# One decoder layer on one core: sixteen of the twenty up-weight block sums move from accumulating transfers to VectorE

### What is the reference?

```python
def swiglu(x, wg, wu, wd):
    return (jax.nn.silu(x @ wg) * (x @ wu)) @ wd

x = layer_norm(DN_ALPHA * x + 0.5 * swiglu(x, wg_l[0], wu_l[0], wd_l[0]), g_l[0], b_l[0])
y, ks, vs, cs = token_mixer(x, attend, conv_prev, w_in_l, conv_w_l, w_out_l)
x = layer_norm(DN_ALPHA * x + y, g_l[1], b_l[1])
x = layer_norm(DN_ALPHA * x + 0.5 * swiglu(x, wg_l[1], wu_l[1], wd_l[1]), g_l[2], b_l[2])
```

### What was edited?

Pairs 0 and 1 of each feed-forward keep the accumulating transfers. For pairs 2 to 9 VectorE adds block 22 into block 21 itself, a tensor_tensor of 128 x 1024 float32, placed directly ahead of s2; it waits for both blocks and counts up a new semaphore, `s1_by_dve`, on which s2 and the high part of step 3 then wait. POOL's loops over `second_row_sum` end after two pairs.

```diff
+        def own_sum(j):
+            return j >= 2
+
+        def own_sums(f, j):
+
+            return (N_PAIRS - 2) * f + j - 1
...
                 elif s == 3:
-                    act.wait_ge(s1_summed[j % 2], 32 * ((N_PAIRS * f + j) // 2 + 1))
+                    if own_sum(j):
+                        act.wait_ge(s1_by_dve, own_sums(f, j))
+                    else:
+                        act.wait_ge(s1_summed[j], 32 * (f + 1))
...
                 if i == 2:
-                    dve.wait_ge(s1_summed[j % 2], 32 * (q // 2 + 1))
+                    if own_sum(j):
+                        dve.wait_ge(s1_by_dve, own_sums(f, j))
+                    else:
+                        dve.wait_ge(s1_summed[j], 32 * (f + 1))
...
                 _, f, j, s = UNITS[n]
+                if s == 2 and own_sum(j):
+                    n0 = pair_unit(f, j)
+                    for b in ("21", "22"):
+                        dve.wait_ge(weights_in[RAW[n0, b]], ARRIVED[n0, b])
+                    nc.vector.tensor_tensor(raw((n0, "21"), 1), raw((n0, "21"), 1), raw((n0, "22"), 1), ALU.add
+                                            ).then_inc(s1_by_dve, 1)
                 if s == 2 and j:
                     block_sum(f, j, 2)
                     block_sum(f, j, 0)
...
-            for j in range(N_PAIRS):
+            for j in range(2):
                 second_row_sum(0, j)
...
-            for j in range(N_PAIRS):
+            for j in range(2):
                 second_row_sum(1, j)
```

More of the change, by code:

```diff
@@ L463, in build @@
         s1_summed = [sem(f"s1_summed{i}") for i in range(2)]
+        s1_by_dve = sem("s1_by_dve")
         p1_copied = sem("p1_copied")
@@ L2587, in second_row_sum @@
                     nc.gpsimd.dma_start(raw(key, QT)[:, k:k + 2, :], w[:, QT + k:QT + k + 2, (2 + 2 * j) * P:(4 + 2 * j) * P],
-                                        accum_op=ALU.add).then_inc(s1_summed[j % 2], 16)
+                                        accum_op=ALU.add).then_inc(s1_summed[j], 16)
             for n in POOL_LO:
                 weight_lo(n)
-            for j in range(N_PAIRS):
+            for j in range(2):
                 second_row_sum(0, j)
```

### What did one profiled run look like?

How to read it: one execution, slowest core, us unless ns; L and a number is a source line. 1 busy time by engine, 2 the same in 40 slices (tenths; PEclk the granted TensorE clock), 3 DMA queues, 4 the chain that set the end, 5 groups by cost and what they waited for, 6 DMA issues and landing times.

```text
span 995.3 us, 18041 instructions
## 1 busy us (share of the span) xinstructions
PE 976.2 (98%) x7491; PEld 954.0 (96%) x7491; DVE 656.1 (66%) x931; ACT 461.9 (46%) x745; POOL 113.3 (11%) x116
## 2 busy tenths in 40 slices
PE   8999999999999999999999999999999999999995
PEld 7999999999999999998888999999999999999995
DVE  4898642567776468736664688998634587784457
ACT  4574521255545234546564466664521345653231
POOL 1100000101100000115324001000000000000003
PEclk9999999999999999999999999999999999999998
DMA  9646356444435344361121456264453444435402
GB/s 240 156 119 167 125 101 156 99 122 116 110 96 173 103 121 91 114 190 44 43 84 44 140 150 196 41 177 101 138 146 66 100 105 115 127 123 191 135 20 90
DMA packets 142989, 118.90 MB, mean 119 GB/s; under 512 B 13863, under 2 KB 140619, under 8 KB 142893
## 3 DMA queue, kind: packets, MB, share of 16 engines
q1 hardware_dynamic: 130756, 105.51, 35.7%
q0 software_dynamic: 10880, 10.49, 7.6%
q10 hardware_dynamic: 1272, 1.77, 1.4%
HBM read 113.74 MB, written 5.02 MB: 119 GB/s over the span
## 4 chain that ended last, share of the span: by engine, by line
PE 88%; DVE 7%; ACT 2%; issue 2%; DMA 1%; SPq 0%; DVEq 0%; ACTq 0%
PE banks L1118 38%; PE banks L1132 26%; PE banks L922 18%; DVE w_lo L1922 2%; PE banks L1308 1%; PE banks L1352 1%; PE banks L1354 1%; DMA x_rows<-in_x_prompt 1%; DVE more_lo L1922 1%; DVE t_raw L1968 1%; DVE w_sum L1914 0%; DVE w_raw L1914 0%; PE banks L1326 0%; PE banks L976 0%; ACT more_hi L1447 0%
## 5 line engine op out<-in xcount | busy, mean ns | idle before, releaser
L1132 PE MATMUL banks<-h_hi,w_hi 128*128 128x280 f32 (+3 forms) x480 | 139.4, 290 | 0.0
L1132 PE MATMUL banks<-h_hi,w_lo 128*128 128x280 f32 (+3 forms) x480 | 139.1, 290 | 0.0
L1132 PE MATMUL banks<-h_lo,w_hi 128*128 128x280 f32 (+3 forms) x480 | 138.9, 289 | 0.0
L922 PE MATMUL banks<-x_hi,w_hi 128*128 128x280 f32 (+2 forms) x416 | 126.4, 304 | 3.3 <-DVE w_lo L2328 1.5
L922 PE MATMUL banks<-x_lo,w_hi 128*128 128x280 f32 (+2 forms) x416 | 120.1, 289 | 0.0
L922 PE MATMUL banks<-x_hi,w_lo 128*128 128x280 f32 (+2 forms) x416 | 120.0, 288 | 0.0
L1118 PE MATMUL banks<-x_hi,w_hi 128*128 128x280 f32 (+1 forms) x400 | 116.4, 291 | 0.8 <-DVE x_res L2112 0.4
L1118 PE MATMUL banks<-x_hi,w_lo 128*128 128x280 f32 (+1 forms) x400 | 116.2, 291 | 0.0
L1118 PE MATMUL banks<-x_lo,w_hi 128*128 128x280 f32 (+1 forms) x400 | 115.9, 290 | 0.0
L1894 DVE TENSOR_TENSOR w_lo<-w_raw,w_hi 128x1024 fp32r<-128x1024 f32 (+1 forms) x64 | 76.5, 1196 | 55.6 <-ACT w_hi L1431 55.0
L1118 PE MATMUL banks<-t_hi,w_hi 128*128 128x280 f32 (+1 forms) x336 | 97.7, 291 | 0.5 <-ACT silu_g L1527 0.5
(11 more groups left out here) (237 smaller groups left out, 2642.5 us busy)
## 6 DMA issues: line engine op xcount, KB each, us to landing
w_raw<-in_ffn_w_down SPq DMA_DIRECT2D x30, 512.0 KB, 4.4
more_raw<-in_ffn_w_down SPq DMA_DIRECT2D x28, 512.0 KB, 4.1
w_raw<-in_ffn_w_gate SPq DMA_DIRECT2D x23, 512.0 KB, 4.1
w_raw<-in_ffn_w_up SPq DMA_DIRECT2D x23, 512.0 KB, 5.2
more_raw<-in_ffn_w_up SPq DMA_DIRECT2D x20, 512.0 KB, 5.2
more_raw<-in_ffn_w_gate SPq DMA_DIRECT2D x20, 512.0 KB, 4.1
w_raw<-in_w_in SPq DMA_DIRECT2D x14, 512.0 KB, 4.3
more_raw<-in_ffn_w_up POOLq DMA_DIRECT2D x20, 256.0 KB, 4.6
```

The lines of the kernel that those rows point to most:

```text
L922: mm = nc.tensor.matmul(out[:, 0:n], w[:, t, :], x(k), start=(k == ends[0] and w is hi and x is rhs_hi), stop=(k == ends[1] and w is lo))
L1132: mm = nc.tensor.matmul(out, w[:, k - k0, c * P:(c + 1) * P], h[:, k, at], start=(k == 0 and w is hi and h is h_hi), stop=(ku == KU - 1 an ...
```

### What were the times without the change?

| | |
|---|---|
| time, median of 3 (range) | 996.09 us (996.06 to 997.67) |
| the profiled execution | 997.05 us, span 995.3 us, mean TensorE clock 0.996 |
| TensorE matmul busy | 976.2 us, 98% of the span, 7491 matmuls |
| VectorE busy | 656.1 us, 66% |
| ScalarE busy | 461.9 us, 46% |
| GpSimd (POOL) busy | 113.3 us, 11% |
| HBM read and written | 113.74 MB and 5.02 MB, 119 GB/s over the span |

### What was predicted before the run?

TensorE was taken as the bound, with a closed VectorE-ScalarE chain only 0.9 us shorter per pair. Terms 2.4 + 3.4 + 5.0 + 0.8 = 11.6 us gave 1007.7 us against the median, range 1001.0 to 1011.0 us.

### Faster or slower?

Slower: a run takes 1.1% more time than it did.

The changed kernel takes 1007.32 us (median of 4 runs, 1007.11 to 1007.76) against 996.08 us before: a ratio of 1.0114, 95% interval 1.0102 to 1.0126. That is 11.2 us more; the forecast was 1007.7 us, in a range of 1001.0 to 1011.0 us.

What follows compares the result with a forecast made beforehand.

Steps and rivals of the forecast that it cites:

- What goes costs nothing: Removing 32 accumulating transfers and their POOL issue: 0 us, at most 0.7 us won.
- The price between starts, 2.40 us in place of 1.14: VectorE, low part to s2: each addition adds 1.26 us where VectorE is late, s2 waiting for its result.
- Pairs 1 and 2 pay in full, 5.0 us: Start of each feed-forward, chain already late: two additions of 1.26 us go through fully, 2.5 us each time.
- Pairs 4 to 8 of f=0, 2.4 + 0.4 us: First feed-forward: s2 0.84 us late against 0.37 us slack, five stalls of 0.47 us, plus longer matmuls.
- Pairs 4 to 8 of f=1, 3.4 + 0.4 us: Second feed-forward: stalls of 0.56, 0.67 and three of 0.71 us ahead of step 6, plus longer matmuls.
- Ten longer matmuls, 0.8 us: TensorE, pairs 4 to 8: each of ten stalls makes one matmul 0.37 in place of 0.29 us.
- The addition for pair 4 is free: In the down projection, where VectorE already waits 1.95 us at the same place: 0 us.
- What it would show: Changed profile: TensorE's c22 waits 8 to 10 us, 12 to 14 entries; copy waits about 2 us; VectorE busy 20 us more.
- the pauses swallow it: Rival: VectorE, busy 71%, takes the additions in its idle time, nothing late: 996.1 us; chance 0.07.
- Only the late start pays: Rival: lateness in pairs 4 to 8 stays within slack, only 5.0 us remain: 1001.1 us; chance 0.07.
- the transfers were the brake: Rival: transfers' traffic delayed sums; removing it wins up to 0.7 us: 995.4 us; chance 0.04.
- full price everywhere: Rival: chain late in pairs 4 to 8 too, every addition costs 1.26 us: 1014.5 us; chance 0.06.

Runs made afterwards that it cites:

- No sum: Changed kernel without the new VectorE sum; 32 transfers gone, waits for the two blocks kept: 996.14 us, ratio 1.0000 to the kernel before.
- transfers kept: Kernel before, all 40 accumulating transfers, plus a same-size VectorE operation on block 11 at the new sum's place, pairs 2 to 9; s2 waits for it: 1007.89 us.
- nobody waits: Kernel before, 40 transfers, with the added VectorE operation on block 12, which s2 neither reads nor waits for, pairs 2 to 9: 1005.58 us, ratio 1.0096.
- sum earlier: Changed kernel with VectorE's own sum moved ahead of the low part of step 1: 998.37 us, ratio 1.0025 to the kernel before.
- pairs 4 to 9 only: Changed kernel with the change for pairs 4 to 9 only; pairs 0 to 3 keep the accumulating transfers: 1002.16 us, ratio 1.0065.
- sum and one more: Changed kernel plus a second same-size VectorE operation on block 11 behind each new sum, with s2 waiting for it: 1024.66 us, ratio 1.0286.

### Why was the prediction right?

- **What goes costs nothing**: right. "No sum" puts it at 0.0 us of time and +0.08 us of pair span, where up to 0.7 us of gain had been allowed.
- **The price between starts, 2.40 us in place of 1.14**: right, 2.40 us in the rows above, and 1.26 and not 1.14 us for the operation that is waited for, which "transfers kept" beside "nobody waits" confirms.
- **Pairs 1 and 2 pay in full, 5.0 us**: right. From pair 0's step 5 to pair 2's step 6 of f=0 it was 104.12 - 57.30 = 46.82 us and is 105.48 - 56.16 = 49.32 us, 2.50 us more. From pair 9's step 6 of f=0 to pair 2's step 6 of f=1 it was 695.55 - 317.95 = 377.60 us and is 702.10 - 322.01 = 380.09 us, 2.49 us more.
- **Pairs 4 to 8 of f=0, 2.4 + 0.4 us**: measured from pair 2's to pair 9's step 6, 216.53 us against 213.83 us, 2.70 us. The hole ahead of step 6 (0.45 us in pair 5) is the 0.47 us of the forecast.
- **Pairs 4 to 8 of f=1, 3.4 + 0.4 us**: measured 212.41 us against 208.82 us, 3.59 us, with five nearly equal holes ahead of step 6 (0.66 to 0.68 us; in pair 4 some 0.1 us of it was there before). The step that let pairs 6 to 8 cost 0.04 us more than pair 5, by lateness carried over, shows as 0.01 to 0.02 us. The pause ahead of the low part says why: it is still 1.09 us in pair 5 (the row at 819.80 above), over the 1.04 us of a late pair, so no lateness was left to carry.
- **Ten longer matmuls, 0.8 us**: nine. The sum counted one for pair 4 of f=1, but that matmul was 0.37 us long in the kernel before already, as the prediction itself says. With the lateness carried over (0.1 us) and rounding upwards (0.1 us), this is the 0.3 us by which the sum of 11.6 us was above the measured 11.28 us.
- **The addition for pair 4 is free**: right. It stands in the down projection, where s2, behind it, starts 0.58 us later than in the earlier trace rows, in a run that was 1.36 us later at that point (105.48 against 104.12 us at pair 2's step 6), and nobody waits:

```profile
177.47 1.22 DVE L1950 TENSOR_TENSOR w_raw<-w_raw 128x1024 f32<-128x1024 f32 x1
178.72 1.22 DVE L1928 TENSOR_TENSOR more_sum<-w_raw 128x1024 f32<-128x1024 f32 x1
```

- **What it would show**: 13 entries on c22 as expected, but 7.2 us and not 8 to 10 us; in f=0 the first is in pair 2, for the hole in pair 1, 0.22 us by the starts, is too short for this view. The forecast took holes between starts; the view's brackets are about 0.16 us smaller each, and 13 x 0.16 = 2.1 us makes up the difference. ScalarE's copy holds TensorE for 2.0 us, as forecast. VectorE's busy time rose by 18.6 us and not by 20 us: 16 x 1.22 us, less some 0.9 us, for in pairs 5 to 9 the sum overlaps the low part ahead of it by 0.09 us (starts 1.14 us apart, 1.23 us long), where s2 had stood apart before. VectorE's rounds of 22.2 and 21.9 us came as 255.02 - 232.87 = 22.15 us and 21.84 us from c22 to c22:

```profile
255.02 0.73 DVE L2051 TENSOR_TENSOR ln_sq<-ln_sq,banks 128x560 f32<-128x560 f32 x1
...
848.71 0.72 DVE L2051 TENSOR_TENSOR ln_sq<-ln_sq,banks 128x544 f32<-128x544 f32 x1
```

The rival "the pauses swallow it" was refuted by the change itself, and made true by "sum earlier": the pause of 1.5 us is real, but only an operation that stands ahead of it in the queue can use it. "Only the late start pays" falls with the 6.3 us of "pairs 4 to 9 only", and "the transfers were the brake" with "no sum". Of "full price everywhere" the second operation shows when it would have been right: once the first has eaten the slack.

One thing remains argued and not shown: why the second feed-forward's first pairs run as late as they do. The runs change what is added there, not the lateness.

### What carries over to other kernels?

An engine at 71% can be the bound: follow its order of time through one round, add the answers of the other engines that it has to wait for, and compare that length with the round of the engine that you think is the bound; here 20.75 against 21.7 us left 0.9 us for 1.26 us of work. Then read the slack of each thing that the bound engine takes from it, for a delay is paid at the first of these that runs out. Work that has to be added goes ahead of the instruction that waits, not behind it: one line's move took the loss from 11.3 to 2.4 us.

### What did the hardware show unexpectedly?

Thirty-two accumulating transfers of 256 KB, 8.4 MB of 118.9 MB, together with 39 us of POOL's issue, could be taken away or left beside VectorE's work without a measurable change (996.14 against 996.15 us; with the operation in place 11.38 against 11.28 us of pair span): VectorE's operations have the same 1.22 us with and without them. And TensorE, once it has waited, gives a matmul of 0.37 us in place of 0.29 us, with the next start 233.95 - 233.74 = 0.21 us later in place of 0.13 us. The length of the wait does not matter to this first matmul: 0.37 us after 0.29 us of wait in pair 5 as after 1.46 us in pair 2 of f=1 and after 2.33 us in "sum and one more". But behind those 2.33 us the granted clock fell to 0.50 for some 3 us, and 1.55 us were lost, while it stayed at 1.00 after 2.60 us in f=1. What decides between the two, no run here shows.
